# Score products split by key head on two row halves, and normalisations applied on VectorE

**Profiler page.** How to read it: one execution, slowest core, us unless ns; L and a number is a source line. 1 busy time by engine, 2 the same in 40 slices (tenths; PEclk the granted TensorE clock), 3 DMA queues, 4 the chain that set the end, 5 groups by cost and what they waited for, 6 DMA issues and landing times.

```text
span 2826.8 us, 57933 instructions; the slowest of 8 cores (2812.3 to 2826.8 us)
## 1 busy us (share of the span) xinstructions
PE 2653.2 (94%) x20844; PEld 1731.2 (61%) x20844; DVE 1277.8 (45%) x2430; ACT 1311.5 (46%) x2561; POOL 951.2 (34%) x663
## 2 busy tenths in 40 slices
PE   4689999999999999999999998899999999999996
PEld 2357777777777777777777676675444444444442
DVE  5665565556556556555555563112222221232222
ACT  4566666767667667766766663221111110111111
POOL 0333333333333333333433334222333322333322
PEclk8799999999999999999999999899999999999998
DMA  9744333334333333333324326554444344444331
GB/s 258 231 119 105 88 94 98 98 84 109 95 85 104 104 90 98 98 98 91 103 84 115 80 91 158 134 157 134 158 149 142 141 151 152 173 157 141 141 113 75
DMA packets 110139, 345.86 MB, mean 122 GB/s; under 512 B 11680, under 2 KB 11680, under 8 KB 99744
## 3 DMA queue, kind: packets, MB, share of 16 engines
q1 hardware_dynamic: 72208, 199.27, 20.7%
q10 hardware_dynamic: 17920, 100.67, 10.6%
q0 software_dynamic: 19728, 42.21, 9.7%
HBM read 250.10 MB, written 134.22 MB: 136 GB/s over the span
## 4 chain that ended last, share of the span: by engine, by line
PE 76%; ACT 6%; DMA 5%; issue 5%; DVE 4%; POOL 3%; ACTq 0%; SPq 0%; DVEq 0%; POOLq 0%
PE psum L818 25%; PE psum L850 24%; PE psum L772 8%; PE psum L663 4%; PE psum L681 4%; PE psum L679 4%; DMA hsc<-arena 2%; PE psum L730 2%; POOL arena L870 1%; PE psum L738 1%; POOL arena L872 1%; DMA out<-arena 1%; ACT L684 1%; DMA arena<-w_gu 1%; PE psum L671 1%
## 5 line engine op out<-in xcount | busy, mean ns | idle before, releaser
L818 PE MATMUL psum<-arena 128*128 128x256 bf16 x8192 | 1000.8, 274 | 45.5 <-ACT arena L821 26.6
L850 PE MATMUL psum<-arena 128*128 128x512 bf16 x4096 | 892.1, 379 | 12.2 <-DVE arena L857 8.9
L818 PEld LDWEIGHTS psum<-arena 128*128 128x128 bf16 x8192 | 782.9, 98 | 194.2 <-issue 67.9
L850 PEld LDWEIGHTS psum<-arena 128*128 128x128 bf16 x4096 | 399.6, 98 | 498.0 <-issue 24.6
L823 POOL TENSOR_TENSOR arena<-arena 128x512 bf16<-128x512 f32 x256 | 268.1, 1047 | 603.4 <-ACT arena L821 263.6
L788 POOL TENSOR_TENSOR arena<-arena 128x1024 f32<-128x1024 f32 x128 | 306.6, 2395 | 460.9 <-ACT arena L785 454.9
L821 ACT ACTIVATE arena<-psum 128x512 f32<-128x512 f32 x512 | 302.4, 594 | 330.6 <-PE psum L818 291.5
L650 ACT ACTIVATE arena<-arena 128x1 f32<-128x1 f32 x320 | 91.8, 290 | 771.6 <-DVE arena L863 644.3
L733 DVE SCALAR_TENSOR_TENSOR arena<-psum,arena 128x512 f32<-128x512 f32 x380 | 255.9, 685 | 227.5 <-PE psum L730 174.5
L857 DVE SCALAR_TENSOR_TENSOR arena<-psum,arena 128x512 f32<-128x512 f32 x128 | 88.5, 692 | 589.0 <-PE psum L850 511.0
L870 POOL TENSOR_TENSOR arena<-arena 128x1024 f32<-128x1024 f32 x62 | 145.6, 2349 | 563.1 <-ACT arena L867 563.1
(11 more groups left out here) (85 smaller groups left out, 2217.0 us busy)
## 6 DMA issues: line engine op xcount, KB each, us to landing
hsc<-arena SPq DMA_DIRECT2D x256, 256.0 KB, 2.5
arena<-hsc ACTq DMA_DIRECT2D x64, 1024.0 KB, 5.6
arena<-x SPq DMA_DIRECT2D x64, 512.0 KB, 4.8
x1s<-arena SPq DMA_DIRECT2D x64, 512.0 KB, 3.3
arena<-x1s ACTq DMA_DIRECT2D x32, 1024.0 KB, 5.8
out<-arena SPq DMA_DIRECT2D x32, 1024.0 KB, 5.0
arena<-xt POOLq DMA_DIRECT2D x64, 256.0 KB, 5.0
arena<-w_ff SPq DMA_DIRECT2D x32, 512.0 KB, 5.7
```

What stands on the lines that cost most here:

```text
L818: R.pe(lambda e, fc=fc, ph=ph, z=z: [e.matmul(ph.ap[:, z * 256:(z + 1) * 256], lhsT=w1q[fc // 4].ap[:, c, (fc % 4) * 128:(fc % 4 + 1) * 12 ...
L850: R.pe(lambda e, s_=s_, q=q: [e.matmul(ps[s_][hf].ap, lhsT=hb[fc // 16].ap[:, fc % 16, s_ * 128:(s_ + 1) * 128], rhs=w2c[fc // 4].ap[:, fc ...
```

**Starting point.**

| what | value |
|---|---|
| time, median of 3 runs | 2823.64 us (2820.36 to 2826.41) |
| the profiled execution: its own time | 2828.33 us |
| its span on the profiled core (core 3, the slowest) | 2826.8 us |
| spans of all cores | 2812.3 to 2826.8 us |
| busy: TensorE, VectorE, ScalarE, GpSimd | 2653.2, 1277.8, 1311.5, 951.2 us |
| score products (L730), 380 of them | 129.0 us busy |
| DMA, mean | 122 GB/s |

**Computes.**

```python
proj = jnp.einsum('bsd,de->bse', x, w_in[l])
q, k, v, gu, gv = jnp.split(proj, SPLITS, axis=-1)
attn = banded_window_attention(q, k, v, sink[l])
gu = jax.nn.gelu(gu, approximate=False)
gv = jax.nn.gelu(gv, approximate=False)
sgu = chunked_spatial_gating(gu, gv, gmlp_ln_g[l], gmlp_ln_b[l],
                             w_spatial[l], b_spatial[l])
mixed = jnp.concatenate([rms_norm(attn, attn_norm_g[l]),
                         rms_norm(sgu, gmlp_norm_g[l])], axis=-1)
mix_out = jnp.einsum('bse,ed->bsd', mixed, w_out[l])
x = layer_norm(ALPHA * x + mix_out, ln1_g[l], ln1_b[l])
h = jnp.square(jax.nn.relu(jnp.einsum('bsd,df->bsf', x, w_ff1[l])))
ff_out = jnp.einsum('bsf,fd->bsd', h, w_ff2[l])
x = layer_norm(ALPHA * x + ff_out, ln2_g[l], ln2_b[l])
```

**Change tried.** q is kept as one dense tile of 512 columns per block, its rows 0 to 63 for the query heads of key head 0 and rows 64 to 127 for those of key head 1, written by one copy instead of two, and the zero fill of the q tiles goes away. Each key block gets two score products in one step, of 64 rows each, one per row half, into the two score banks; bias, exp, value products and the division are ordered by key head, and the tiles after exp grow from 4 to 6. Four scalings (the gating's LayerNorm, both RMS norms, the first LayerNorm of the layer) are done by one VectorE tensor_scalar instead of a ScalarE activation, and two small products for the LayerNorms' bias go away. The waits of an operation are issued in a fixed order.

```diff
@@ -252,7 +252,7 @@
             known = {}
             for o in streams[name]:
                 waits = {}
-                for d in o.deps:
+                for d in sorted(o.deps, key=lambda d: d.idx):
                     if d.is_dma:
                         s = dmasem[d.sem]
                         waits[s] = max(waits.get(s, 0), d.semval)
@@ -439,7 +439,7 @@
     NXT = 3
     xT = [A.buf(f"xT{i}", BF16, [8, 128]) for i in range(NXT)]
     NQZ = 2
-    qz = [A.buf(f"qz{i}", BF16, [4, 256]) for i in range(NQZ)]
+    qz = [A.buf(f"qz{i}", BF16, [512]) for i in range(NQZ)]
     NKT = 5
     kT = [A.buf(f"kT{i}", BF16, [128]) for i in range(NKT)]
     NVA = 6
@@ -454,7 +454,7 @@
     NSG = 4
     sgu_n = [A.buf(f"sgu_n{i}", BF16, [512]) for i in range(NSG)]
     sS = [A.buf(f"sS{i}", F32, [512]) for i in range(2)]
-    NPT = 4
+    NPT = 6
     pT = [A.buf(f"pT{i}", BF16, [512]) for i in range(NPT)]
     attn_f = [A.buf(f"attn_f{i}", F32, [512]) for i in range(1)]
     attn_n = [A.buf(f"attn_n{i}", BF16, [512]) for i in range(2)]
@@ -608,7 +608,7 @@
           [tmpA], [tmpB], 384)
     R.dve(lambda e: e.tensor_scalar(out=tmpB.ap, in0=tmpB.ap, scalar1=1.0, scalar2=NEG, op0=ALU.min, op1=ALU.mult),
           [tmpB], [tmpB], 384)
-    b2v = biasT.ap.rearrange("p j (i h q) -> p j i h q", i=4, h=2)
+    b2v = biasT.ap.rearrange("p j (h i q) -> p j i h q", i=4, h=2)
     dd3 = dd.rearrange("p (j q) -> p j q", j=3)
     mk3 = tmpB.ap.rearrange("p (j q) -> p j q", j=3)
     for ic in range(4):
@@ -616,10 +616,6 @@
             R.dve(lambda e, ic=ic, h2=h2: e.scalar_tensor_tensor(out=b2v[:, :, ic, h2, :], in0=dd3, scalar=-slopes[ic + 4 * h2],
                                                                  in1=mk3, op0=ALU.mult, op1=ALU.add),
                   [tmpA, tmpB], [biasT], 384)
-    for i in range(NQZ):
-        R.pool(lambda e, i=i: e.iota(qz[i].ap.rearrange("p a b -> p (a b)"), [[0, 1024]], base=0, channel_multiplier=0,
-                                     allow_small_or_imprecise_dtypes=True), [], [qz[i]], 512)
-
     V_FRONT, V_SGU, V_ATT, V_MIX, V_FFX, V_FF = 0.0, 0.41, 0.75, 1.69, 5.2, 5.9
 
 
@@ -663,9 +659,7 @@
             R.pe(lambda e, ic=ic, pq=pq: [e.matmul(pq.ap[:, ic * 128:(ic + 1) * 128], lhsT=w_in_q.ap[:, c, ic * 128:(ic + 1) * 128], rhs=xt.ap[:, c, :],
                                                    start=(c == 0), stop=(c == 7)) for c in range(8)],
                  [xt, w_in_q], [pq], [128] * 8)
-        q3 = pq.ap.rearrange("p (i t) -> p i t", i=4)
-        R.dve(lambda e: e.tensor_copy(out=dst.ap[0:64, :, 0:128], in_=q3[0:64]), [pq], [dst, gate[b]], 512)
-        R.act(lambda e: e.activation(out=dst.ap[64:128, :, 128:256], in_=q3[64:128], func=AF.Copy), [pq], [dst], 512)
+        R.dve(lambda e: e.tensor_copy(out=dst.ap, in_=pq.ap), [pq], [dst, gate[b]], 512)
         pk = nextq()
         kt, va = kT[b % NKT], vaug[b % NVA]
         R.pe(lambda e: [e.matmul(pk.ap[:, 0:128], lhsT=w_in_kv.ap[:, c, 0:128], rhs=xt.ap[:, c, :],
@@ -692,10 +686,8 @@
         R.dve(lambda e: e.bn_stats(out=st6[p].ap, in_=g.ap), [g], [st6[p]], 512)
         R.dve(lambda e: e.bn_aggr(out=mv[p].ap, in_=st6[p].ap), [st6[p]], [mv[p]], 26)
         rsqrt(mv[p].ap[:, 1:2], mv[p], epsA, 1.0, lnv[p], rstd[p])
-        R.dve(lambda e: e.scalar_tensor_tensor(out=nmr[p].ap, in0=mv[p].ap[:, 0:1], scalar=-1.0, in1=rstd[p].ap,
-                                               op0=ALU.mult, op1=ALU.mult), [mv[p], rstd[p]], [nmr[p]], 1)
-        R.act(lambda e: e.activation(out=vn[p].ap, in_=g.ap, func=AF.Identity, bias=nmr[p].ap, scale=rstd[p].ap),
-              [g, nmr[p], rstd[p]], [vn[p]], 512)
+        R.dve(lambda e: e.tensor_scalar(out=vn[p].ap, in0=g.ap, scalar1=mv[p].ap[:, 0:1], scalar2=rstd[p].ap,
+                                        op0=ALU.subtract, op1=ALU.mult), [g, mv[p], rstd[p]], [vn[p]], 512, 2)
         R.pe(lambda e: [e.matmul(psM.ap[:, g * 64:(g + 1) * 64], lhsT=wsT.ap[:, g, :], rhs=vn[p].ap[:, g * 64:(g + 1) * 64],
                                  start=True, stop=True) for g in range(8)], [wsT, vn[p]], [psM], [64] * 8)
         sf, gub = sgu_f[0], gu_sb[b % NGU]
@@ -706,9 +698,9 @@
         R.act(lambda e: e.activation(out=dst.ap, in_=sf.ap, func=AF.Square, accum_out=ssq_s[p].ap),
               [sf], [dst, ssq_s[p]], 740)
         rsqrt(ssq_s[p].ap, ssq_s[p], epsA, 1.0 / 512.0, lnv_s[p], rs_s[p])
-        R.act(lambda e: e.activation(out=dst.ap, in_=sf.ap, func=AF.Identity, scale=rs_s[p].ap), [sf, rs_s[p]], [dst], 512)
-
-    esv = esink.ap.rearrange("p (h i) -> p i h", h=2)
+        R.dve(lambda e: e.tensor_scalar(out=dst.ap, in0=sf.ap, scalar1=rs_s[p].ap, scalar2=None, op0=ALU.mult),
+              [sf, rs_s[p]], [dst], 512, 2)
+
     pn = [0, 0]
 
     def attention(m):
@@ -718,43 +710,39 @@
         js = [j for j in range(3) if 0 <= m - 1 + j < NB]
         qs = qz[m % NQZ]
         af = attn_f[0]
-        afv = af.ap.rearrange("p (h i d) -> p i h d", h=2, i=4)
-        for pr in range(2):
-            pts = []
-            for j in js:
-                pS, sSb = psS[pn[0] % 2], sS[pn[0] % 2]
+        pts = [[], []]
+        for j in js:
+            kt = kT[(m - 1 + j) % NKT]
+            R.pe(lambda e, kt=kt: [e.matmul(psS[h].ap, lhsT=kt.ap[64 * h:64 * h + 64, :], rhs=qs.ap[64 * h:64 * h + 64, :],
+                                            start=True, stop=True) for h in range(2)], [kt, qs], psS, [512, 128])
+            for h in range(2):
+                sSb = sS[h]
                 ptb = pT[pn[1] % NPT]
-                pn[0] += 1
                 pn[1] += 1
-                kt = kT[(m - 1 + j) % NKT]
-                R.pe(lambda e, kt=kt, pS=pS, pr=pr: [e.matmul(
-                    pS.ap, lhsT=kt.ap, rhs=qs.ap[:, 2 * pr:2 * pr + 2, :].rearrange("p a b -> p (a b)"), start=True, stop=True)],
-                    [kt, qs], [pS], [512])
-                R.dve(lambda e, j=j, pr=pr, pS=pS, sSb=sSb: e.scalar_tensor_tensor(
-                    out=sSb.ap, in0=pS.ap, scalar=0.125, in1=biasT.ap[:, j, pr * 512:(pr + 1) * 512],
-                    op0=ALU.mult, op1=ALU.add), [pS, biasT], [sSb], 512)
+                R.dve(lambda e, j=j, h=h, sSb=sSb: e.scalar_tensor_tensor(
+                    out=sSb.ap, in0=psS[h].ap, scalar=0.125, in1=biasT.ap[:, j, h * 512:(h + 1) * 512],
+                    op0=ALU.mult, op1=ALU.add), [psS[h], biasT], [sSb], 512)
                 R.act(lambda e, sSb=sSb, ptb=ptb: e.activation(out=ptb.ap, in_=sSb.ap, func=AF.Exp), [sSb], [ptb], 512, "el")
-                pts.append((ptb, vaug[(m - 1 + j) % NVA]))
-            R.pe(lambda e, pts=pts: [e.matmul(psO.ap[:, s_ * 65:s_ * 65 + 65], lhsT=ptb.ap[:, s_ * 128:(s_ + 1) * 128],
-                                              rhs=va.ap[:, s_ % 2, :], start=(k == 0), stop=(k == len(pts) - 1))
-                                     for s_ in range(4) for k, (ptb, va) in enumerate(pts)],
-                 [t[0] for t in pts] + [t[1] for t in pts], [psO], [65] * (4 * len(pts)))
-            o3 = psO.ap.rearrange("p (s d) -> p s d", s=4)
-            o4 = psO.ap.rearrange("p (i h d) -> p i h d", i=2, h=2)
-            dn, ri = den[pr], rinv[pr]
-            R.dve(lambda e, pr=pr, dn=dn, o4=o4: e.tensor_tensor(
-                out=dn.ap.rearrange("p (i h) -> p i h", i=2), in0=o4[:, :, :, 64], in1=esv[:, 2 * pr:2 * pr + 2, :], op=ALU.add),
-                [psO, esink], [dn], 4)
+                pts[h].append((ptb, vaug[(m - 1 + j) % NVA]))
+        for h in range(2):
+            ph_ = pts[h]
+            R.pe(lambda e, h=h, ph_=ph_: [e.matmul(psO.ap[:, i * 65:i * 65 + 65], lhsT=ptb.ap[:, i * 128:(i + 1) * 128],
+                                                   rhs=va.ap[:, h, :], start=(k == 0), stop=(k == len(ph_) - 1))
+                                          for i in range(4) for k, (ptb, va) in enumerate(ph_)],
+                 [t[0] for t in ph_] + [t[1] for t in ph_], [psO], [65] * (4 * len(ph_)))
+            o3 = psO.ap.rearrange("p (i d) -> p i d", i=4)
+            dn, ri = den[h], rinv[h]
+            R.dve(lambda e, h=h, dn=dn, o3=o3: e.tensor_tensor(out=dn.ap, in0=o3[:, :, 64], in1=esink.ap[:, 4 * h:4 * h + 4], op=ALU.add),
+                  [psO, esink], [dn], 4)
             R.dve(lambda e, dn=dn, ri=ri: e.reciprocal(out=ri.ap, in_=dn.ap), [dn], [ri], 4)
-            R.dve(lambda e, pr=pr, o4=o4, ri=ri: e.tensor_tensor(
-                out=afv[:, 2 * pr:2 * pr + 2], in0=o4[:, :, :, 0:64],
-                in1=ri.ap.rearrange("p (i h) -> p i h", i=2).unsqueeze(3).to_broadcast([128, 2, 2, 64]), op=ALU.mult),
-                [psO, ri], [af], 256)
+            R.dve(lambda e, h=h, o3=o3, ri=ri: e.tensor_tensor(
+                out=af.ap[:, h * 256:(h + 1) * 256].rearrange("p (i d) -> p i d", i=4), in0=o3[:, :, 0:64],
+                in1=ri.ap.unsqueeze(2).to_broadcast([128, 4, 64]), op=ALU.mult), [psO, ri], [af], 256)
```

(10 more changed lines are left out.)

**After the run.** The kernel now needs 1.1% less time.

The kernel with the change takes 2792.3 us in the median (2791.73 to 2794.41, 4 runs) against 2824.41 us before (2820.36 to 2826.41, 4 runs): a ratio of 0.9889, with a 95% interval of 0.9872 to 0.9907. The profiled execution took 2794.41 us; its slowest core's span is 2792.8 us. Some executions of the experiments were disturbed by a low clock, so every ratio in this text is one of undisturbed runs to undisturbed runs.

The account below looks back on a forecast made before the run. The prediction took TensorE to bound the mixed stretches of attention, gating and first feed-forward product. Its sum was 2824 - 40 + 12 - 8 + 5 = 2793 us, range 2768 to 2820 us in 8 of 10.

Parts of the forecast that it names:

- the overlap of the row halves: In attention's score products on TensorE: the two of a pair run at once, saving at most 40 us over 190 pairs; chance 0.85.
- 12 us for changing the array's layout: On TensorE around each score pair: switching the array's layout gives back an estimated 12 us, between nothing and 32 us.
- the term of 28 us: TensorE's score pairs: 40 us saved by running row halves at once, less 12 us for the array's layout change.
- The rival: TensorE empties before and after every score pair, 0.34 us against 0.21 saved: 25 us lost, 2848 us; slower given 0.11.
- 8 us less waiting: TensorE's idle time, often a wait for small ScalarE operations: about 8 us of 39.3 us in 1300 comes back.
- 5 us lost to the new order: In the mixed stage: 5 us lost to the new order and to both score banks being tied up as one.
- The net of 3 us: TensorE's waiting: 8 us of idle time won back, less 5 us lost to the new order and tied-up score banks.
- VectorE "has room": VectorE, busy under 60% in the mixed stretches, takes the four normalisation operations, each at most about 0.69 us per 512 elements.

**Why the prediction was right in its number and wrong in its main step.**

**Main cause.** The kernel became 1.1% faster (2824.41 to 2792.3 us) because TensorE waits less while attention, gating and the first feed-forward step run mixed, and not because score products overlap. The time from TensorE's first product to the last one of the first feed-forward step fell from 1914.4 to 1882.2 us; the second feed-forward step stayed as it was. In the 32 blocks from the 17th to the 48th, which went from 844.0 to 830.6 us, the products themselves take 802 and 799 us, counted by the usual distance of their starts; the rest, TensorE's waiting, fell from 41.8 to 31.6 us. Either half of the change alone is enough: the four normalisations moved to VectorE alone gave 0.9893 of the time before, the split by key head alone (dense q, score pairs, six tiles) 0.9867, and both together 0.9889. With the overlap taken out of the split alone (score products over all 128 rows, same order on TensorE) the ratio was still 0.9867 (0.9809 to 0.9924).

**The number.** 2793 us was forecast and 2792.3 measured. That is luck: two errors of about 25 us each, one either way, cancel.

**What failed: the overlap of the row halves, 40 us saved less 12 us for changing the array's layout.** The overlap is there: the two products of a pair end 0.39 us after they begin, where one alone took 0.38. But what the layout change costs was put at 12 us, 0.06 us per pair, an estimate between nothing and 32 us that no row supported, and the records show about 0.21: the pair holds TensorE for 0.32 us where one product alone held it for 0.22 (0.10 more), the eight matmuls ahead of it take 0.97 instead of 0.87 us (0.10 again), and the one behind it 0.01 us more. That makes 0.43 us, and a pair of full-row products takes 0.43 us too. So the 190 pairs paid about the 40 us that they saved, and the term of 28 us was worth nothing that TensorE's records can show. With the overlap undone in the finished kernel the ratio was 0.9916 against 0.9889, some 7 us with intervals that overlap (3 us in the 32 blocks); that kernel also writes k by two copies, so that not all of the 7 us need be the overlap. The Trainium skill (TensorEngine Tiling, Key Properties) says that changing the tiling mode drains TensorE; the trace is in line with it, with 0.10 us on either side. It also says there that tiles work in parallel; the 0.39 us agree.

**The rival named the right mechanism.** The strongest way to a slower kernel was, in the prediction, that the engine empties before and after every pair, for 0.34 us a pair against 0.21 us saved, a loss of 25 us. Time is lost on both sides of a pair, but about 0.21 us, which comes out even instead of at a loss.

**What was far too small: 8 us less waiting, and 5 us lost to the new order.** The net of 3 us should have been nearly the whole 32. Its direction and place were right (waits of TensorE for ScalarE, 26.3 us between 200 and 1500 us before and 14.9 after); its size was guessed from the recorded idle time. That time is too short, because the modelled end of a matmul hides up to 0.16 us of each gap behind busy time (a product is shown with 0.38 us and the next may start after 0.22): in the 32 blocks the records show 4.3 us less idle time (29.5 to 25.2), and the starts show 10.2 us less waiting.

**VectorE "has room" was half right.** The prediction gave VectorE four more operations per block at no price. Its load rose by 214 us, to 53% of the span. But its operations came to stand in TensorE's way: between 200 and 1500 us waits for the scores' bias went from 4.3 to 8.0 us, and 5.1 us for the gating's normalisation are new. The halves don't add up: the split alone ran the 32 blocks in 823 us, and with the normalisations moved as well they took 830.6. The split alone waits 6.4 us for VectorE and 8.7 for ScalarE, and the whole change 14.9 and 14.9. The normalisations' new place accounts for the 5.1 us; why the waits for ScalarE rose, though it has less to do, was not found out.

**What the waits hang on, and what stays open.** Four simpler explanations did not bring the gain: a fixed order of waits (0.9968, with the same waits in the trace), another order from the scheduler through one assumed duration (0.9963, interval 0.9922 to 1.0004), six tiles after exp instead of four (0.9968, 32 blocks at 844 to 847 us), and six tiles with q's second copy on VectorE (1.0045). The second of these stays in play as a part: in its profiled execution the first feed-forward step was through 13 us sooner than with the fixed order of waits alone (1901.8 against 1915.3 us). ScalarE's load isn't the whole reason either, as the split alone leaves it at 872 of 892 us and has the fewest waits (18.2 us recorded idle against 39.3 before). That leaves, for the split, the grouping of the scores in pairs by key head, with the dense q tile and the order that come with it; it was present in every kernel with a split's gain, and missing in the one that had the six tiles and ScalarE rid of its q copy. Why it shortens the waits was not taken apart further: it halves the number of score steps, changes their order against the exp and the value products, and lets the list scheduler place everything anew. For the normalisations, that they relieve ScalarE (892 to 742 us in 1300) is in line with the waits that vanished, but no run separated that from the shift of the order that came with it. With q written by two copies again the split's 32 blocks lost 14 of their 21 us, while the kernel as a whole stayed at 0.9877, which the intervals don't tell from 0.9867; so the middle of the stage alone doesn't give the end.

**What to carry to other kernels.**

Price a change of the array's layout where it happens: a single pair of half-row matmuls inside a stream of full-row ones saved 0.11 us and paid as much at its two edges. Several pairs in a row might pay; no run here shows it. On an engine that is 97% busy the waiting that is left is worth looking at first, by the starts in the timeline rather than by the recorded idle time, and over the whole stage: a stretch between two marks can get shorter because work moved out of it. And when two parts of a change each bring the whole gain alone, their gains need not add up: measure each alone, since one of them may be costing something (here the normalisations on VectorE cost 7 us per 32 blocks on top of the split).

**What the runs showed of the hardware that was not expected.**

The normalisations of 512 columns on VectorE (tensor_scalar from float32 to bf16, input and output in SBUF) are held up by a running operation of GpSimd. In the kernel after, VectorE between 400 and 450 us (start, duration):

```profile
415.07 2.19 DVE L744 TENSOR_SCALAR arena<-arena 128x512 bf16<-128x512 f32 x1
430.99 0.49 DVE L701 TENSOR_SCALAR arena<-arena 128x512 bf16<-128x512 f32 x1
```

and GpSimd at the same time:

```profile
414.62 2.35 POOL L774 TENSOR_TENSOR arena<-arena 128x1024 f32<-128x1024 f32 x1 [6.19 <-DVE arena L771]
...
428.80 1.04 POOL L809 TENSOR_TENSOR arena<-arena 128x512 bf16<-128x512 f32 x1 [4.33 <-DVE arena L696]
...
435.55 1.04 POOL L809 TENSOR_TENSOR arena<-arena 128x512 bf16<-128x512 f32 x1 [5.71 <-ACT arena L807]
```

The normalisation at 430.99 ran with GpSimd idle (429.84 to 435.55) and took 0.49 us. The one at 415.07 began 0.45 us into a GpSimd product that ended at 414.62 + 2.35 = 416.97, and ended itself at 417.26, 0.29 us later. The gating's normalisation (L689) mostly starts together with a GpSimd product of 1.04 us, hence its mean of 1242 ns; the median of the attention's (L744) is 486 ns and its longest 2653. Between 200 and 1500 us these three lines began 70 times while a GpSimd operation was running, and ended after it each time, mostly by 0.28 to 0.29 us where no second GpSimd operation followed. One that had begun 0.23 us ahead of a GpSimd product took its usual 0.48 us, and the scores' bias (L722), which reads one input from PSUM, took 0.66 to 0.69 us in all 296 cases, with GpSimd running or not. The Trainium skill (GPSIMD Engine Reference, Specifications) says that GpSimd shares its SBUF interfaces with VectorE, with contention when VectorE runs in a 2-port mode or has two inputs in SBUF. The trace agrees that the two get in each other's way, and shows the size: the VectorE operation lasted until the GpSimd one was over, and a little more. In which mode it ran, no run here shows.
